# Values of five attentions two slots behind their turns, with inverses and pads moved ahead

## The diff under test

In C0, C1, C2, D and A the values of a unit run two slots after its turns were issued, at the start of the slot, ahead of the turns of a later unit; before, they ran one slot after, behind the turns. Each of these windows is therefore cut into one slot more. In D and A the denominators are completed and inverted in an instruction group of its own (`prepare`), ahead of the output. The first two pads of C1 and C2 are ordered at 4 and 2.5 visits before the window instead of 0.5, and wait for the turns of the queries alone and no longer for those of the keys. For the later six of eight pieces, the two halves of a stacked piece of A are put one slot apart. B keeps its slots.

```diff
--- before.py
+++ after.py
@@ -203,7 +203,8 @@
 def slots(name):
 
     begin, end, n = WINDOW[name]
-    return [(step, begin + (end - begin) * step / (n + 4), (end - begin) / (n + 4)) for step in range(n + 4)]
+    count = n + (4 if name == "B" else 5)
+    return [(step, begin + (end - begin) * step / count, (end - begin) / count) for step in range(count)]
 
 
 def in_visit(when):
@@ -784,6 +785,15 @@
                 n_pad[0] += PADS.get(name, 0)
                 for step, at, pace in slots(name):
                     yield at
+                    if 4 <= step < n + 4:
+                        u = step - 4
+                        pe.wait_ge(*ta_act.at(l, group[u]))
+                        pe.wait_ge(*ta_dve.at(l, group[u]))
+                        if u % per_out == 0:
+                            pe.wait_ge(*o_out.at(l, outs + u // per_out))
+                        for out, st, mv, start, stop in values_of(u, O1, probsT[:, u % 2, :]):
+                            last = mm(out, st, mv, start=start, stop=stop)
+                        last.then_inc(*o_ready.up())
                     if 2 <= step < n + 2:
                         u = step - 2
                         lo, hi, _mid = keys(u)
@@ -793,15 +803,6 @@
                         n_att[0] += 1
                         group[u] = n_att[0]
                         transposed(TA, [probs[:, u % 2, P * k:P * k + P] for k in range(lo, hi)], ta_ready, at=lo)
-                    if 3 <= step < n + 3:
-                        u = step - 3
-                        pe.wait_ge(*ta_act.at(l, group[u]))
-                        pe.wait_ge(*ta_dve.at(l, group[u]))
-                        if u % per_out == 0:
-                            pe.wait_ge(*o_out.at(l, outs + u // per_out))
-                        for out, st, mv, start, stop in values_of(u, O1, probsT[:, u % 2, :]):
-                            last = mm(out, st, mv, start=start, stop=stop)
-                        last.then_inc(*o_ready.up())
                     if step < n:
                         if step == 0:
                             for handle, count in begun:
@@ -814,9 +815,9 @@
                         for out, st, mv, start, stop in scores_of(step, S1):
                             last = mm(out, st, mv, start=start, stop=stop)
                         last.then_inc(*s_ready.up())
-                    if tile_of and step >= 11 and (step - 11) % 8 == 0:
+                    if tile_of and step >= 12 and (step - 12) % 8 == 0:
                         yield at + 0.6 * pace
-                        tile = (step - 11) // 8
+                        tile = (step - 12) // 8
                         pe.wait_ge(*o_out.at(l, outs + tile + 1))
                         pe.wait_ge(*td_act.at(l, n_turn[0]))
                         pe.wait_ge(*td_dve.at(l, n_turn[0]))
@@ -1276,9 +1277,9 @@
                             c = u if subs == 1 else 8 * r + u
                             x0 = P * lo + w * r
                             a(probs[:, u % 2, x0:x0 + w], scores[:, u % 2, x0:x0 + w], ACT.Exp, scale=-1.0, bias=stat[:, mins, c:c + 1], accum_out=stat[:, sums, c:c + 1]).then_inc(*(p_ready if r == subs - 1 else act_step).up(own))
-                    if tile_at is not None and step >= 11 and (step - 11) % 8 == 0:
+                    if tile_at is not None and step >= 12 and (step - 12) % 8 == 0:
                         yield at + 0.7 * pace
-                        t = (step - 11) // 8
+                        t = (step - 12) // 8
                         if name == "A" and t == 0:
                             act.wait_ge(*merged_sum.at(l, 4))
                         hi_out(gTh[:, tile_at:tile_at + 4, P * t:P * t + P], group(), td_act)
@@ -1319,6 +1320,8 @@
                                 act.wait_ge(*own.done(l))
                                 a(q_two[64:128, :, half, 1, :], q_pad[64:128, :, 0, :], ACT.Copy).then_inc(*q_zeroed.up(own))
                         for half in range(2):
+                            if half and piece >= 2:
+                                yield slot[4 * piece - 3][1] + 0.8 * slot[0][2]
                             mine = slice(64 * half, 64 * half + 64)
                             act.wait_ge(*own.done(l))
                             a(q_two[mine, 2 * g:2 * g + 2, half, 0, :], qA[mine, 2 * g:2 * g + 2, P * t:P * t + P],
@@ -1330,9 +1333,9 @@
                     done += 8
                     slot = slots(f"C{j}")
                     for h in range(8):
-                        yield slot[h - 1][1] + 0.6 * slot[0][2] if h >= 2 else slot[0][1] - 0.5
+                        yield slot[h - 1][1] + 0.6 * slot[0][2] if h >= 2 else slot[0][1] - 4 + 1.5 * h
                         if h == 0:
-                            act.wait_ge(*td_dve.at(l, turns_done))
+                            act.wait_ge(*td_dve.at(l, turns_done - 4))
                         act.wait_ge(*s_ready.at(l, first + h - 1 if h >= 2 else first))
                         part = slice(64 * (h % 2), 64 * (h % 2) + 64)
                         act.wait_ge(*own.done(l))
@@ -1946,8 +1949,8 @@
                 slot, n = slots("A"), 0
                 for piece in range(8):
                     t, g = piece // 2, piece % 2
-                    yield (slot[4 * piece - 4][1] + 0.8 * slot[0][2] if piece >= 2 else slot[0][1] - 6 + 1.5 * piece) + 0.3
                     for half in range(2):
+                        yield slot[4 * piece - 3 + half][1] + 0.6 * slot[0][2] if piece >= 2 else slot[0][1] - 5.7 + 1.5 * piece
                         n += 1
                         mine, other = slice(64 * half, 64 * half + 64), slice(64 - 64 * half, 128 - 64 * half)
                         dve.wait_ge(*q_hi.at(l, n))
@@ -1963,7 +1966,7 @@
                 dve.wait_ge(*ta_act.at(l, n_att[0]))
                 return TA
 
-            def attention(name, biased, out, per_out, keys=all_keys, tile_at=None):
+            def attention(name, biased, out, per_out, keys=all_keys, tile_at=None, prepare=None):
 
                 first, n = n_unit[0], WINDOW[name][2]
                 n_unit[0] += n
@@ -1982,13 +1985,17 @@
                         if first + step >= 2:
                             dve.wait_ge(*p_ready.at(l, first + step - 1))
                         biased(step, scores[:, step % 2, :])
-                    if 3 <= step < n + 3 and (step - 3) % per_out == per_out - 1:
+                    if prepare is not None and 3 <= step < n + 3 and (step - 3) % 8 == 7:
+                        yield at + 0.5 * pace
+                        dve.wait_ge(*p_ready.at(l, first + step - 2))
+                        prepare((step - 3) // 8)
+                    if 4 <= step < n + 4 and (step - 4) % per_out == per_out - 1:
                         yield at + 0.45 * pace
-                        dve.wait_ge(*o_ready.at(l, first + step - 2))
-                        out(step - 3)
-                    if tile_at is not None and step >= 11 and (step - 11) % 8 == 0:
+                        dve.wait_ge(*o_ready.at(l, first + step - 3))
+                        out(step - 4)
+                    if tile_at is not None and step >= 12 and (step - 12) % 8 == 0:
                         yield at + 0.8 * pace
-                        t = (step - 11) // 8
+                        t = (step - 12) // 8
                         cols = slice(P * t, P * t + P)
                         lo_out(gTl[:, tile_at:tile_at + 4, cols], gTh[:, tile_at:tile_at + 4, cols], group(), td_dve)
 
@@ -2062,25 +2069,27 @@
                             v.tensor_copy(oC[:, j, :, HD * (h - 1 + r):HD * (h + r)], heads(src, 4)).then_inc(*(o_out if r else dve_step).up(own))
                     return out
 
-                def tile_of_heads(with_sink):
-                    def out(u):
-                        t = u // 8
+                def shares_of_heads(with_sink):
+                    def prepare(t):
                         den = stat[:, 8, 8 * t:8 * t + 8]
                         if with_sink:
                             dve.wait_ge(*own.done(l))
                             v.tensor_tensor(den, den, stat[:, 11, 8 * t:8 * t + 8], ALU.add).then_inc(*dve_step.up(own))
                         dve.wait_ge(*own.done(l))
                         v.reciprocal(stat[:, 4, 16:24], den).then_inc(*dve_step.up(own))
-                        dve.wait_ge(*own.done(l))
-                        v.tensor_tensor(heads(otok[:, t % 2, :], 8), heads(O1[:, :], 8), over(stat[:, 4, 16:24], HD), ALU.mult).then_inc(*o_out.up(own))
-                    return out
+                    return prepare
+
+                def tile_of_heads(u):
+                    t = u // 8
+                    dve.wait_ge(*own.done(l))
+                    v.tensor_tensor(heads(otok[:, t % 2, :], 8), heads(O1[:, :], 8), over(stat[:, 4, 16:24], HD), ALU.mult).then_inc(*o_out.up(own))
 
                 yield from attention("C0", biased_near(1, C_SLOPES[0], mins=12), keep_c0, 8, keys=near_keys)
                 for j in (1, 2):
```

(6 more changed lines are left out.)

## The program it belongs to

```python
def hybrid_layer(x, ...):
    h = rms_norm(x, norm1_g)
    (a_q, a_k, a_v, b_q, b_k, b_v, c_qkv, d_cq, d_ckv, d_kr, gates) = jnp.split(h @ w_in, ...)
    oa = windowed_gqa(...)            # A: |i - j| <= 128, 8 heads, a sink logit in the denominator
    ob = differential_attention(...)  # B
    oc = dilated_attention(...)       # C0, C1, C2: 8 heads each, strides 1, 4, 16
    od = latent_attention(...)        # D: 8 heads, all keys
    merged = sum over i of sigmoid(gate_i) * (o_i @ w_branch[i])
    x = x + merged @ w_o
    u = depthwise_conv(rms_norm(x, norm2_g) @ ffn_w_up, ffn_conv_w, ffn_conv_b)
    g, up = jnp.split(u, 2, axis=-1)
    return x + (jax.nn.silu(g) * up) @ ffn_w_down

# one attention, one head and 128 queries:
#   s = q k^T * scale - slope * dist;  p = exp(s - max s);  o = (p v) / sum p
```

## Baseline

| | |
|---|---|
| median of 3 | 2702.33 us (2701.27 to 2704.14) |
| profiled execution, its own time | 2702.53 us |
| its span | 2700.7 us |
| TensorE matmuls (PE) busy | 2628.6 us, 97% |
| TensorE weight loads (PEld) busy | 2207.3 us, 82% |
| VectorE (DVE) busy | 1637.8 us, 61% |
| ScalarE (ACT) busy | 1231.9 us, 46% |
| granted TensorE clock, mean | 0.997 |
| DMA | 83 GB/s over the span |

### One profiled run, no edit

How to read it: one execution, slowest core, us unless ns; L and a number is a source line. 1 busy time by engine, 2 the same in 40 slices (tenths; PEclk the granted TensorE clock), 3 DMA queues, 4 the chain that set the end, 5 groups by cost and what they waited for, 6 DMA issues and landing times. The chain is left out here.

```text
span 2700.7 us, 36172 instructions
## 1 busy us (share of the span) xinstructions
PE 2628.6 (97%) x12982; PEld 2207.3 (82%) x12982; DVE 1637.8 (61%) x3432; ACT 1231.9 (46%) x2514; POOL 1.5 (0%) x6
## 2 busy tenths in 40 slices
PE   7999999999999999999999999999999999999999
PEld 6999987777877778888779998877788777888887
DVE  6554577545666647666664546775356666585665
ACT  5655554444544334333355455544446443343332
POOL 0000000000000000000000000000000000000000
PEclk9999999999999999999999999999999999999999
DMA  5212222222121323332342122221221213333332
GB/s 185 71 56 79 81 65 86 63 71 79 56 78 49 110 94 92 94 103 87 102 122 67 49 85 75 78 86 55 71 79 55 79 47 110 94 94 101 95 101 94
DMA packets 143874, 225.28 MB, mean 83 GB/s; under 512 B 15046, under 2 KB 69458, under 8 KB 142802
## 3 DMA queue, kind: packets, MB, share of 16 engines
q1 hardware_dynamic: 135842, 201.85, 25.1%
q10 hardware_dynamic: 7856, 21.12, 2.1%
HBM read 210.29 MB, written 12.65 MB: 83 GB/s over the span
## 5 line engine op out<-in xcount | busy, mean ns | idle before, releaser
L1481 DVE TENSOR_TENSOR s_wl<-s_raw,s_wh 128x1024 fp32r<-128x1024 f32 (+2 forms) x376 | 453.1, 1206 | 302.2 <-ACT s_wh L961 302.0
L961 ACT ACTIVATE s_wh<-s_raw 128x1024 fp32r<-128x1024 f32 (+2 forms) x376 | 392.0, 1042 | 398.3 <-PE bank L579 308.1
L579 PE MATMUL bank<-s_hTh,s_wh 128*128 128x512 f32 x1216 | 521.4, 429 | 1.6 <-DVE s_work L1839 1.4
L579 PE MATMUL bank<-s_hTh,s_wl 128*128 128x512 f32 x1216 | 475.5, 391 | 0.0
L579 PE MATMUL bank<-s_hTl,s_wh 128*128 128x512 f32 x1216 | 474.4, 390 | 0.0
L579 PE MATMUL bank<-s_wh,s_hTh 128*128 128x512 f32 (+1 forms) x1088 | 458.3, 421 | 4.2 <-DVE s_early L1621 3.3
L579 PE MATMUL bank<-s_wh,s_hTl 128*128 128x512 f32 (+1 forms) x1088 | 426.0, 392 | 0.0
L579 PE MATMUL bank<-s_wl,s_hTh 128*128 128x512 f32 (+1 forms) x1088 | 425.5, 391 | 0.0
L579 PEld LDWEIGHTS bank<-s_hTh,s_wh 128*128 128x128 f32 x1216 | 228.9, 188 | 70.0 <-issue 24.3
L1278 ACT ACTIVATE s_work<-s_work,s_stat 128x128 f32<-128x128 f32 (+3 forms) x320 | 167.5, 524 | 257.8 <-DVE s_work L2053 113.6
L579 PEld LDWEIGHTS bank<-s_hTl,s_wh 128*128 128x128 f32 x1216 | 229.2, 189 | 66.5 <-issue 24.4
(11 more groups left out here) (202 smaller groups left out, 3409.5 us busy)
## 6 DMA issues: line engine op xcount, KB each, us to landing
s_raw<-in_w_in SPq DMA_DIRECT2D x168, 512.0 KB, 3.6
s_raw<-in_ffn_w_up SPq DMA_DIRECT2D x176, 256.0 KB, 3.1
s_raw<-in_ffn_w_down SPq DMA_DIRECT2D x44, 512.0 KB, 3.7
s_raw<-in_w_branch SPq DMA_DIRECT2D x32, 512.0 KB, 3.7
s_raw<-in_w_o SPq DMA_DIRECT2D x16, 512.0 KB, 3.8
x_keep<-s_work ACTq DMA_DIRECT2D x2, 2048.0 KB, 11.3
s_raw<-in_w_in SPq DMA_DIRECT2D x16, 256.0 KB, 2.9
gate_keep<-s_early ACTq DMA_DIRECT2D x4, 1024.0 KB, 4.3
```

Source lines behind the costliest of these rows:

```text
L579: last = mm(PJ[b][:, 0:width], st, mv, start=i == 0 and n == 1, stop=i == ntiles - 1 and n == 3 * chunks)
L961: a(wh[:, k % 3, 0:n], raw[:, s, 0:n], ACT.Copy).then_inc(*hi_split.up(own))
L1481: v.tensor_tensor(wl[:, k % 3, 0:n], raw[:, k % 2, 0:n], wh[:, k % 3, 0:n].bitcast(F32), ALU.subtract).then_inc(*tile_split.up(own))
```

## Expected

The prediction took TensorE to bound the kernel, busy 2628.6 of 2700.7 us. Waits removed, 8 to 9 us, less about 4 us given back, left a net gain of 4 to 5 us: 2698 us, range 2689 to 2706.

## Measured

Run time stayed within half a per cent, up by 0.35%.

The changed kernel took 2711.6 us (median of 5; 2708.7 to 2714.17) against 2702.33 us: a ratio of 1.0035, 95% interval 1.0024 to 1.0045. It is slower, by 9.3 us. The profiled execution of it, of 2708.7 us with a span of 2706.9 us, is the fastest of the five, so the trace shows some 6 of these 9 us.

A forecast was written before the change was run, and what follows sets the result against it.

The forecast's parts named there:

- the closer slots: Windows of C0, D and A go from 36 to 37 slots, C1 and C2 from 12 to 13; no time given.
- all that was given back: Values open the slot ahead of the turns, so output deadlines come earlier: about 4 us lost.
- The pads: Scores waiting for query pads of C1 and C2: first pair comes 3.5 visits early, winning 3 of 4.2 us.
- Inverses and A's halves: Inverting ahead saves some 0.3 us at each of 5 waits, 1.5 us; A's halves apart may free 1 us.
- The gain forecast: TensorE's waits removed by the change, summed over its parts: 8 to 9 us.
- The late values: A whole slot more between eviction and use removes the values' 3.1 us wait for ScalarE's evictions of turned probabilities.
- can only win back waits: TensorE is busy 2628.6 of 2700.7 us, so only its waits can be won; those touched are 18 us.
- The output banks: Each of 7 waits for an output grows by up to 1.1 us, and some new ones appear: about 4 us.
- The strongest rival: Output banks of some 32 tiles bind; half by a full turn lose 16 to 18 us: 2710 us; slower by over 0.2%: 0.10.

## Review

### Why the prediction was wrong

The forecast was 2698 us with 2689 to 2706; the kernel took 2711.6 us.

**The main cause.** The change cuts each window of C0, C1, C2, D and A into one slot more, 37 for 36 or 13 for 12, so that the values have a place one slot later. The slots are the points by which the engines' streams are merged into one planned order; to squeeze them by 3% or 8% puts every stage of an attention at another place among the weight splits (mostly 1.22 us each on VectorE), the evictions of dense banks and the turns of the next queries. With the added slot alone, and no other edit, the kernel took 2718.3 us against 2701.6, ratio 1.0061 (1.0048 to 1.0073). With the first pads earlier, the inverses ahead of the output and A's query halves apart, as in the change, and the values one slot behind as before, the added slot took the ratio to the kernel before from 0.9966 to 1.0026, some 16 us. With the values two slots behind as well, and the slots at their old distance (the additional slot put behind the window's end, in A ahead of its start), the ratio was 0.9987; with the closer slots of the change it is 1.0035, some 13 us more. In each of the three pairs it costs more than the 9.3 us by which the change is slower.

**The step that failed.** The prediction named the closer slots in one sentence, "36 to 37 in a window for C0, D and A and 12 to 13 for C1 and C2", and gave them no term of the sum. It counted 4 us for all that was given back, from the order of values and turns. The missing term is 13 to 17 us. I had read the waits as if they belonged to the stages that they were listed under, and could only shrink or grow with these stages' own slack. They belong to the merged order. That two neighbours on VectorE may change places was nowhere in the count. In A of layer 0 they did: the same weight split of 1.22 us stands ahead of the output of a full bank in the changed kernel and behind it at the old distance of A's slots, and TensorE waits 2.65 against 1.34 us.

**The pads: right in mechanism, wrong in sum.** The prediction counted 3 us for the first pads of C1 and C2. The first pad of C1 did cease to make TensorE wait: with pads, inverses and halves alone, C1's window in layer 0 fell from 92.2 to 91.0 us and all waits for pads from 4.2 to 2.1 us. In the full change they rose to 8.1 us. The third pad of C2, which the change edits only by the closer slots, now came up on ScalarE behind four exponentials, a weight split and the weights of C's combination, and TensorE waited 1.74 us for it in each layer (here layer 0; start, us, what, idle before):

```profile
312.61 1.04 ACT L962 ACTIVATE s_wh<-s_raw 128x1024 fp32r<-128x1024 f32 x1
313.75 0.26 ACT L1378 ACTIVATE s_stat<-s_stat 128x64 f32<-128x64 f32 x1
314.09 0.63 ACT L1342 ACTIVATE s_q_pad<-s_work 64x512 f32<-64x512 f32 x1
314.78 0.94 PE L816 MATMUL bank<-s_work,s_q_pad 128*128 128x128 f32 x6 [1.74 <-ACT s_q_pad L1342]
```

That wait (1.74 to 2.09 us) is in all four kernels that have the added slot inside C2's window, the one with nothing else changed among them, and in none of the four that have C2's slots at the old distance. The longest, 2.4 us, was for C2's eighth pad in layer 0, also behind a weight split.

**Inverses and A's halves: undersized.** They were put at 1.5 and 1 us. With pads, inverses and halves alone the kernel took 2692.45 us, 9.1 us less; A's window alone gave 3.0 and 3.6 us in the two layers; 1.7 of the 3.6 are a stretch of lower clock that fell away. Among it is the wait for ScalarE's evictions of turned probabilities, 3.1 us over the kernel, which the prediction credited to the late values. It went without them, and it went with the added slot alone as well, so no single part can be named as its cure. The gain forecast, 8 to 9 us, is there, from fewer parts than I thought.

**The late values: no net gain.** The prediction held that a slot more between eviction and use removes 3.1 us. At the old distance of the slots the late values took the ratio from 0.9966 (0.9954 to 0.9979) to 0.9987 (0.9978 to 0.9996), a cost of some 6 us if anything, and it lies in C2 (4.7 and 4.0 us); at the new distance from 1.0026 to 1.0035, with intervals that overlap, since C0 and C2 win 13.2 us and D and A lose 13.4. The prediction also said that the change can only win back waits. But TensorE's busy time fell as well, from 2628.6 to 2621.9 us: scores that stand behind turns instead of values follow one another faster, 86.1 against 93.3 us over the kernel. Why they do wasn't tried.

**The output banks: right in mechanism, mis-sized, and not decisive.** The prediction had the 7 waits for an output bank grow by about 4 us in all because the values now open the slot. They grew by 7.5, from 9.0 to 16.5 us, and with the turns put ahead of the values again they were 9.6 us, so this mechanism is shown. It is another sum than the predicted one, with 17 waits in place of 7. The prediction took 0.273 us for each turn, up to 1.1 us for four. That is how long one is recorded; they start 0.109 us apart (median in the trace before), so two to four of them hold the values back by 0.2 to 0.4 us. Nor do these waits decide the time: the kernel with the turns ahead again took 2713.8 us, no less than the changed one, as waits for pads rose to 10.5 us and TensorE's busy time by 6.3 us; and the kernel with the slots at their old distance has 16.9 us of them and took 2699.5 us. The strongest rival, 2710 us by half of the output banks binding, came near the time by the wrong road: it wanted 16 to 18 us from these banks, and counted some 32 of them where the five windows have 40 in the two layers.

**What the sum is now.** Pads, inverses and halves give 9 us; the added slot takes 13 to 16 at that point, depending on whether the values are late; the late values take some 6 at the old distance and about 2, unresolved, at the new. By either order: 0.9966, then 1.0026 with the slot, then 1.0035 with the late values; or 0.9966, then 0.9987 with the late values, then 1.0035 with the slot.

**What stays open.** Which of inverses and halves gives most of the gain in A wasn't tried. That the cost of the slot is the order of neighbours on VectorE and ScalarE is best shown for A, where two kernels differ in A's slots only (their distance, and a start one slot earlier; 11 us, ratios 1.0029 and 0.9987, and its window 140.6 and 139.3 us against 135.6 and 135.2) and the trace has the split on the other side of the output. Distance and start weren't changed apart. For C2 the wait for the third pad comes and goes with the closer slots, but it is 1.7 us of a cost of 3.8 and 6.6. The rest of C2 and all of C0 are argued from waits and clock. There the place of the cost even changes with the company: with the values not late the added slot costs C0 and C2 9.5 and 10.4 us over both layers and A 0.4; with them late it costs C0 2.1, D 4.2 and A 8.9 us, and gives 4.9 us back in C2. The distance of the slots isn't good or bad by itself.

### What to carry to other kernels

In a kernel whose engines' streams are merged by planned times, a change of the plan's grid is a change of everything in it. Give it a term of its own, and measure it alone before it is shipped in company: here an empty slot alone cost 16.7 us and hid a gain of 9.1 us. When a stage needs a place further on, put it behind the old grid (a slot past the window's end, or the window opened a slot sooner) and leave the distances as they are; here this kept 13 us. No run shows that it does so in another kernel. And a wait that moves from one row to another isn't a gain: look at the length of the window.

### What the runs showed of the hardware

TensorE counts as busy for 97 to 98% of the span in kernels that are 26 us apart (2621.9 us in the changed kernel, 2637.7 with the added slot alone, 2624.0 with pads, inverses and halves alone). The Trainium skill ("Trainium Kernel Development and Optimization", Best Practices) says to judge a kernel's distance from its roofline by other measures than the matmuls' busy share, and that consistent bubbles can mean that SBUF or PSUM has run out. The first agrees with these rows; as to the second, the values wait 9.0 to 19.8 us for the single output bank, and no run gave them a second one.

I hadn't expected that waits of 2 to 3 us in a stream that is otherwise full would be followed by a lower clock. The mean granted clock was 0.998 with pads, inverses and halves alone (span 2689.8 us) and 0.995 with the added slot on top (span 2710.1 us): 0.2% and 0.5% of the two spans, 5 and 14 us. So some 8 of the 20 us between these two profiled executions are clock and not waiting, as far as three digits tell. In the changed kernel a wait of 2.65 us at 716.8 us was followed by a granted clock of 0.79 over 8 us; where that wait was 1.34 us, the clock stayed at 1.00. The two levels are 2.4 and 1.2 GHz. The Trainium skill ("TensorE: Matmul & The Clock Gate", What's actually happening) says that a gate passes only a part of the clock's pulses according to how busy the engine has been; the direction agrees with these stretches. Work behind the drop is slower too, and shows as busy time, so a wait that is read off the list of waits can be less than its cost. No run changed a wait alone, so this stands on stretches compared and not on a test; and in layer 1 of the changed kernel another wait of 2.65 us, at 2061.4 us, was followed by no drop (1.00 from 2060 to 2070 us).
